# A hybrid decoder block on eight cores: chunk sums, conditioning loads and mixing-weight sums moved

**Profiler page.** One profiled execution on the slowest core, in us unless ns is written; L12 is line 12 of the kernel. 1 busy time (PEld: TensorE's weight loads), 2 busy tenths in 40 slices (PEclk: granted clock), 3 DMA queues, 4 the chain that ended last, 5 costly groups with the idle time before them and its releaser, 6 DMA issues.

```text
span 2282.0 us, 42858 instructions; the slowest of 8 cores (2275.0 to 2282.0 us)
## 1 busy us (share of the span) xinstructions
PE 2203.7 (97%) x13324; PEld 1276.7 (56%) x13324; DVE 1489.3 (65%) x2098; ACT 1054.1 (46%) x1871; POOL 823.4 (36%) x905
## 2 busy tenths in 40 slices
PE   4989999999998999999999999999999999999998
PEld 3545555555554888886666666644444444444443
DVE  4654256776777788887666666687666675565564
ACT  2552254656563433344444455478877871111111
POOL 0011197747532577764111111200000123444443
PEclk9999999999999999999999999999999999999999
DMA  9978546568867568648555554656656556444442
GB/s 260 257 230 239 152 153 188 141 163 220 217 157 196 175 153 155 144 150 266 178 178 167 171 185 153 210 192 171 159 132 166 172 176 214 177 167 184 167 165 111
DMA packets 127588, 411.59 MB, mean 180 GB/s; under 512 B 11268, under 2 KB 61572, under 8 KB 107400
## 3 DMA queue, kind: packets, MB, share of 16 engines
q1 hardware_dynamic: 104472, 315.51, 42.5%
q0 software_dynamic: 21168, 90.19, 17.9%
q10 hardware_dynamic: 1728, 3.15, 0.4%
HBM read 311.29 MB, written 154.14 MB: 204 GB/s over the span
## 4 chain that ended last, share of the span: by engine, by line
PE 87%; DMA 6%; DVE 3%; issue 2%; ACT 1%; POOL 1%; SPq 0%; DVEq 0%; ACTq 0%; POOLq 0%
PE ps L515 19%; PE ps L614 16%; PE ps L640 16%; PE ps L380 13%; PE ps L253 6%; PE ps L532 5%; PE ps L573 4%; DMA big<-x 3%; PE ps L539 2%; PE ps L447 1%; DMA big<-wmix 1%; DMA big<-hTd 1%; PE ps L406 1%; PE ps L421 1%; PE ps L586 1%
## 5 line engine op out<-in xcount | busy, mean ns | idle before, releaser
L515 PE MATMUL ps<-big 128*128 128x256 bf16 x4144 | 463.4, 273 | 6.5 <-DVE big L1157 4.5
L515 PEld LDWEIGHTS ps<-big 128*128 128x128 bf16 x4144 | 403.0, 98 | 66.7 <-issue 13.7
L614 PE MATMUL ps<-big 128*128 128x512 bf16 x1792 | 388.4, 379 | 3.7 <-DVE big L1610 1.5
L640 PE MATMUL ps<-big 128*128 128x512 bf16 x1792 | 387.4, 379 | 2.7 <-ACT big L730 1.6
L380 PE MATMUL ps<-big 128*128 128x512 bf16 x1536 | 361.4, 380 | 0.0
L614 PEld LDWEIGHTS ps<-big 128*128 128x128 bf16 x1792 | 174.6, 98 | 216.4 <-issue 7.7
L640 PEld LDWEIGHTS ps<-big 128*128 128x128 bf16 x1792 | 175.1, 98 | 214.8 <-issue 4.1
L380 PEld LDWEIGHTS ps<-big 128*128 128x128 bf16 x1536 | 143.3, 98 | 145.0 <-issue 3.5
L2036 POOL TENSOR_TENSOR big<-big 128x512 bf16<-128x512 f32 x64 | 85.1, 1330 | 348.9 <-DVE big L1215 348.6
L1355 DVE TENSOR_TENSOR big<-ps,big 128x384 f32<-128x384 f32 (+1 forms) x192 | 121.2, 632 | 135.3 <-PE ps L408 135.1
L253 PE MATMUL ps<-big 128*128 128x512 bf16 x768 | 174.3, 384 | 11.7 <-DVE big L1315 6.7
(11 more groups left out here) (187 smaller groups left out, 3264.0 us busy)
## 6 DMA issues: line engine op xcount, KB each, us to landing
big<-x SPq DMA_DIRECT2D x64, 512.0 KB, 7.4
fd<-big SPq DMA_DIRECT2D x128, 256.0 KB, 3.0
big<-fd SPq DMA_DIRECT2D x32, 1024.0 KB, 8.1
big<-wsd SPq DMA_DIRECT2D x34, 896.0 KB, 8.0
big<-hsd SPq DMA_DIRECT2D x14, 1792.0 KB, 11.7
big<-w_ada SPq DMA_DIRECT2D x24, 1024.0 KB, 9.2
wsd<-big POOLq DMA_DIRECT2D x20, 1024.0 KB, 10.4
x1s<-big SPq DMA_DIRECT2D x32, 512.0 KB, 4.0
```

Of the source, the lines that this page charges most:

```text
L515: mm = E.matmul(self.psf(b)[:, s * 256:(s + 1) * 256], lhsT=self.ws[tiles[s]][:, wi, k, :], rhs=h[:, hi, k, :], start=first and s == 0 and ...
L614: mm = E.matmul(self.psf(b), lhsT=self.w1t[q][:, wi, k, c * 128:(c + 1) * 128], rhs=h[hi][:, k, :], start=first and k == 0, stop=k == 3, s ...
L640: mm = E.matmul(self.psf(b), lhsT=rows[:, j, :], rhs=self.w2t[q][:, c, wi, :], start=first and j == 0, stop=j == 15, skip_group_check=True)
```

**Starting point.**

| | before |
|---|---|
| time, median of 3 runs | 2284.35 us (2284.04 to 2284.85) |
| time of the profiled execution | 2283.59 us |
| its span, slowest core (all cores) | 2282.0 us (2275.0 to 2282.0) |
| TensorE, matmul | 2203.7 us, 97% |
| VectorE | 1489.3 us, 65% |
| ScalarE | 1054.1 us, 46% |
| GpSimd | 823.4 us, 36% |

**Reference program.**

```python
# D_MODEL 1024, SEQ 4096, BATCH 8, 12 heads of 128 in 3 dilation groups (1, 4, 16), D_FF 4096
mod = (silu(c) @ w_ada + b_ada)[:, None, :]
shift1, scale1, gate1, shift2, scale2, gate2 = jnp.split(mod, 6, axis=-1)
h = rmsnorm(x, g_norm_mix) * (1.0 + scale1) + shift1
proj = h @ w_in
q, k, v, cb, cc, cx, g_a, g_b = jnp.split(proj, split_pts, axis=-1)
# windowed causal attention per dilation group, ALiBi, groups merged by their softmax denominators
y_attn = o_attn @ w_branch_attn
u = causal_short_conv(cc * cx, conv_w)          # three taps per channel
y_conv = (cb * u) @ w_branch_conv
merged = sigmoid(g_a + ba) * y_attn + sigmoid(g_b + bb) * y_conv
x = x + gate1 * (merged @ w_out)
h2 = rmsnorm(x, g_norm_mlp) * (1.0 + scale2) + shift2
x = x + gate2 * (square(relu(h2 @ w_mlp_in)) @ w_mlp_out)
return rmsnorm(x, g_norm_final)
```

**Change tried.**

- SyncE no longer issues the eight loads of w_ada; ScalarE issues them as its first instructions. SyncE waits for the sixth of them before it loads rows 4 to 7.
- The T sums of chunks 0 to 7 are made in chunks 4 to 8 of the front (`T_SUMS`). Their stores, and the store of the first chunk of hT, are issued after the last load of x.
- The third value weight is loaded after the first four units of the third chunk, not after the second chunk.
- Eight weight tiles are summed in the front, from an earlier chunk on, and twelve in the attention, one each 72/11 steps.
- In the convolution of the first chunk the first tap is made by ScalarE, not by GpSimd.
- The counts of the waits on the tile stores follow.

```diff
--- before.py
+++ after.py
@@ -22,15 +22,16 @@
 ROWB = 415 * 512
 LEAD = 18
 PAIRS = tuple((2 * q, 2) for q in range(8))
+T_SUMS = ((), (), (), (), (0,), (1, 2), (3, 4), (5, 6), (7,))
 NQ = 42
 PLAIN = ((1, 2), (0, 3))
 ORDER = ((2, 0, 1, 3), (3, 0, 1, 2))
 OUT = (('P1', 0), ('P2', 1), ('P6', 4), ('P5', 3), ('P7', 5), ('P3', 6), ('P4', 2))
 OUT_LAST = (('P1', 0), ('P5', 3), ('P2', 1), ('P6', 4), ('P7', 5), ('P3', 6), ('P4', 2))
 MIX = [(4608 + 1024 * m, i) for m in range(3) for i in range(4)] + [(7680 + 1024 * m, i) for i in range(4) for m in range(2)]
-EARLY = 5
-EARLY_LOAD = (11, 13, 15, 17, 19)
-EARLY_SUM = (14, 16, 18, 20, 22)
+EARLY = 8
+EARLY_LOAD = (8, 9, 10, 13, 14, 15, 18, 19)
+EARLY_SUM = (11, 12, 13, 16, 17, 18, 21, 22)
 TILES = (4, 8, 0, 5, 9, 1, 6, 10, 2, 7, 11, 3, 12, 13, 14, 15, 16, 17, 18, 19)
 
 
@@ -647,6 +648,10 @@
         sem, free = self.sem, self.free
 
 
+        for cg in range(4):
+            for h in range(2):
+                E.dma_start(out=self.wst[cg][:, 4 * h:4 * h + 4, :], in_=self.io['w_ada'][cg][:, 4 * h:4 * h + 4, :]
+                            ).then_inc(sem('wst%d' % (2 * cg + h)), 16)
         E.wait_ge(sem('small'), 80)
         E.activation(out=self.c_sig, in_=self.c_sb, func=AF.Sigmoid).then_inc(sem('cact'), 1)
         for i in range(4):
@@ -836,7 +841,7 @@
 
         j, g = HEADS[hi]
         if hi == 0:
-            E.wait_ge(self.sem('wsto0'), 32)
+            E.wait_ge(self.sem('wsto0'), 48)
         if hi >= 2:
             self.wait_free(E, ('sc', (hi - 2) * 16 + 15))
         E.dma_start(out=self.bias4[hi % 2], in_=self.io['abias'][4 * g + j]).then_inc(self.sem('bias%d' % (hi % 2)), 16)
@@ -893,6 +898,8 @@
 
     def act_conv(self, E, t, n):
         c, m = divmod(n, 3)
+        if m == 1:
+            self.act_tap0(E, c)
         if m:
             return
         b = self.wait_full(E, ('cc', t, c))
@@ -906,6 +913,15 @@
 
 
         self.wait_free(E, ('o', t, ('P3', 'P4')[n // 2], n % 2))
+
+    def act_tap0(self, E, c):
+
+        E.wait_ge(self.sem('head'), c + 1)
+        self.wait_free(E, ('cx', 0, c))
+        if c >= 2:
+            self.wait_free(E, ('cb', 0, c - 2))
+        E.activation(out=self.ub[c % 2], in_=self.z[:, 0:512], func=AF.Copy,
+                     scale=self.convw[:, c * 3:c * 3 + 1]).then_inc(self.sem('tap0'), 1)
 
     def act_square(self, E, t, n):
         i = (n + 2) % 4
@@ -1007,8 +1023,8 @@
                     self.dve_var(E, i)
                 if u % 2 == 1:
                     self.dve_v(E, c, u)
-                    if c < 8 and u < 8:
-                        self.dve_t_sum(E, c, u // 2)
+                if u < 4 * len(T_SUMS[c]):
+                    self.dve_t_sum(E, T_SUMS[c][u // 4], u % 4)
                 if self.early_sum(self.v_group(c, u), u):
                     self.dve_wsum(E, *self.early_sum(self.v_group(c, u), u))
                 if 2 <= u <= 5 and c < 6:
@@ -1319,7 +1335,7 @@
         b = self.wait_full(E, ('qk', hi, n))
         if n < 2 and hi == 0:
             E.wait_ge(self.sem('tst0'), 64)
-            E.wait_ge(self.sem('wsto2'), 16)
+            E.wait_ge(self.sem('wsto2'), 32)
         if n < 2 and hi == 1:
             self.wait_full(E, ('v', 8, 15))
         if n < 2 and hi >= 2:
@@ -1348,7 +1364,7 @@
         if gp % 16 == 0:
             E.wait_ge(self.sem('bias%d' % (hi % 2)), 16 * (hi // 2 + 1))
         if gp == 0:
-            E.wait_ge(self.sem('wsto1'), 32)
+            E.wait_ge(self.sem('wsto1'), 48)
         b = self.wait_full(E, ('sc', gp))
         if gp >= 3:
             E.wait_ge(self.sem('pt'), gp - 2)
@@ -1709,13 +1725,13 @@
         for c in range(9):
             for q in range(len(self.v_units(c)) // 4):
                 self.pool_v(E, c, 4 * q)
+                if c == 2 and q == 0:
+                    E.dma_start(out=self.wv[2], in_=io['wv'][2]).then_inc(sem('wv2'), 16)
                 g = self.v_group(c, 4 * q)
                 if g in EARLY_LOAD:
                     self.pool_wload(E, EARLY_LOAD.index(g))
                 if self.early_sum(g, 0):
                     self.pool_wstore(E, self.early_sum(g, 0)[0])
-            if c == 1:
-                E.dma_start(out=self.wv[2], in_=io['wv'][2]).then_inc(sem('wv2'), 16)
             if c == 4:
                 self.pool_wq(E, 0)
                 self.pool_wq(E, 1)
@@ -1737,7 +1753,7 @@
             if pm == 1 and hi + 2 < 12:
                 self.pool_wq(E, hi + 2)
             if gp == 0:
-                E.wait_ge(sem('wsto1'), 32)
+                E.wait_ge(sem('wsto1'), 48)
             for i in range(self.ada_done(gp), self.ada_done(gp + 1)):
                 self.pool_ada(E, *divmod(i, 15))
             for j in range(EARLY, 20):
@@ -1821,7 +1837,7 @@
 
     def sum_start(self, j):
 
-        return 73 + 72 * (j - EARLY) // 14
+        return 73 + 72 * (j - EARLY) // 11
 
     def wsum_of(self, j):
 
@@ -2008,7 +2024,7 @@
 
     def pool_conv(self, E, c):
         sem = self.sem
-        z, u, cr = self.z, self.ub[c % 2], self.carry[c]
+        z, cr = self.z, self.carry[c]
         if c == 0:
             self.wait_full(E, ('qk', 11, 15))
         else:
@@ -2016,11 +2032,6 @@
             E.wait_ge(sem('tap0'), c)
         E.memset(z[:, 0:2], 0.0).then_inc(sem('head'), 1)
         self.wait_free(E, ('cx', 0, c))
-        if c >= 2:
-            self.wait_free(E, ('cb', 0, c - 2))
-        E.wait_ge(sem('head'), c + 1)
-        E.tensor_scalar(out=u, in0=z[:, 0:512], scalar1=self.convw[:, c * 3:c * 3 + 1], scalar2=0.0, op0=ALU.mult,
-                        op1=ALU.add).then_inc(sem('tap0'), 1)
         E.tensor_copy(out=cr, in_=z[:, 512:514]).then_inc(sem('carry'), 1)
 
     def pool_gate(self, E, t, f):
@@ -2047,27 +2058,22 @@
             E.dma_start(out=out, in_=io[name]).then_inc(sem('small'), 16)
         for i in range(4):
             self.sp_row(E, i)
-        for cg in range(4):
-            for h in range(2):
-                E.dma_start(out=self.wst[cg][:, 4 * h:4 * h + 4, :], in_=io['w_ada'][cg][:, 4 * h:4 * h + 4, :]
-                            ).then_inc(sem('wst%d' % (2 * cg + h)), 16)
         for i in range(4, 8):
+            E.wait_ge(sem('wst5'), 16)
             self.sp_row(E, i)
-        for c in range(9):
-            if c < 6:
-                for i in range(4):
-                    self.sp_row(E, 4 * (c + 2) + i)
-            if c == 1:
-                for kp in range(4):
-                    self.wait_free(E, ('xT', 0, kp))
-                E.dma_start(out=io['hTd'], in_=self.h_chunk(0)).then_inc(sem('hTd'), 16)
-            if c:
-                E.wait_ge(sem('tsum'), 4 * c)
-                E.dma_start(out=io['hsd'][c - 1][:, 3:7], in_=self.tst[(c - 1) % 2]).then_inc(sem('tst%d' % ((c - 1) % 2)), 16)
-        self.wait_full(E, ('xT', 7, 3))
-        self.sp_adst(E, 0)
-        self.sp_brow(E, 0)
-        self.sp_brow(E, 1)
+        for i in range(8, 32):
+            self.sp_row(E, i)
+        for kp in range(4):
+            self.wait_free(E, ('xT', 0, kp))
+        E.dma_start(out=io['hTd'], in_=self.h_chunk(0)).then_inc(sem('hTd'), 16)
+        for c in range(8):
+            if c == 7:
+                self.wait_full(E, ('xT', 7, 3))
+                self.sp_adst(E, 0)
+                self.sp_brow(E, 0)
+                self.sp_brow(E, 1)
+            E.wait_ge(sem('tsum'), 4 * c + 4)
+            E.dma_start(out=io['hsd'][c][:, 3:7], in_=self.tst[c % 2]).then_inc(sem('tst%d' % (c % 2)), 16)
 
 
         self.sp_vt(E, 0)
```

**Estimate beforehand.** The prediction took TensorE as the bound, busy 2203.7 of 2282.0 us, so gains come only where it waits. Terms 5.5 + 0.5 + 1.5 + 0.5 - 1 = 7 us off 2284.35 gave about 2277 us, range 2270 to 2284.

**Effect.** Change in run time: +1.4%.

| | before | after |
|---|---|---|
| time, median of 5 runs each | 2284.04 us | 2316.61 us |
| time of the profiled execution | 2283.59 us | 2316.61 us |
| its span, slowest core (all cores) | 2282.0 us (2275.0 to 2282.0) | 2315.1 us (2302.2 to 2315.1) |
| TensorE, matmul | 2203.7 us | 2193.2 us |
| first value matmul | 50.12 us | 73.45 us |

The change makes the kernel slower: the ratio of after to before is 1.0145, with a 95% interval of 1.013 to 1.0161. Executions in which one die ran at a lower clock (one of the five after, at 2575.27 us) count in the medians of the table, but are left out of every ratio and comparison here; where that leaves few, their number is given.

What follows compares the result with a forecast made beforehand.

Steps and rivals of the forecast that it cites:

- The start moves little: Before the first value matmul: ScalarE issues w_ada some 4 us earlier but shares DMA engines with rows; gain 0.5 us.
- The way to the other side: Start and end of front: first modulation 5 us later, TensorE stalled 8 us, giving 2290 us; chance of slower 0.09.
- The end of the front: Last part before the attention: later third store and tight seventh T sum, mostly hidden by three spare banks; charge 1 us.
- The other term of the charge: End of the front: ScalarE waits for a third store issued about 7 us later, near 230 us; within the 1 us.
- 5.5 of the 6.7 us behind late rows of x come back: Front until 130 us: moving T sums, their stores and hTd's, and the third value weight later recovers about 5.5 us.
- The attention and the convolution: Attention: 12 tile sums on GpSimd, not 15, gain 1.5 us; convolution: first tap on ScalarE, gain 0.5 us.

**Why the prediction was wrong.**

The prediction was 2277 us, in a range of 2270 to 2284; 2316.61 us was measured. The main cause is the issue of w_ada by ScalarE at the start. Done alone on the kernel before it took the time from 2284.8 to 2305.8 us; undone in the full change it gave 17 us back. The small loads and first rows of x, which VectorE needs first, then shared the DMA engines with 8 MB of w_ada, and the first value matmul came 23.3 us later. The second cause is the first store of T sums, stuck behind the store of the first chunk of hT (hTd) while the earlier tile sums moved their data: with w_ada on SyncE, the hTd store moved behind the last T store took the loss from 14.7 to 3.2 us.

- **"The start moves little", a gain of 0.5 us.** This is the step that failed. The first value matmul moved from 50.12 to 73.45 us. The prediction saw that w_ada would share the DMA engines with rows 0 to 3, and priced it as if the last byte of w_ada set the start. What sets it is the first data that VectorE's stream needs: the small loads, then rows 0 to 3, and only then w_ada. On one queue they had gone ahead of w_ada. On two queues 12 KB took 17.9 us in place of 2.7, the fourth row was taken up at 45.14 us, and the sums of w_ada, 19 us of VectorE that had overlapped its loading, came behind it in one piece. From 5 to 29 us, when rows 0 to 3 were waiting in SyncE's queue and rows 4 to 7 not yet issued, ScalarE's queue moved 6.37 MB in 874 packets and SyncE's 1.25 MB in 900: about as many packets each, so the queue with the small packets got the smaller part. Three other cores show the same, 861 to 870 packets against 885 to 932. With w_ada on ScalarE but issued only once rows 0 to 3 had landed, the kernel took 2286.25 us, in one run. The Trainium skill, "DMA: Bandwidth & Descriptors", section "Issuing engines are not separate DMA queues", says that DMAs of all engines run on the same 16 DMA engines and interleave, and that several issuers save only the time to issue. This trace agrees as to the interleaving, by the packets above. What was saved in issue is 4.35 us (w_ada from 1.07 us, before from 5.42 us), what was lost in order is 23.3 us.
- **The way to the other side: 5 us later at the start, 8 us at the end of the front, 2290 us.** Both kinds of loss came, and both sizes were wrong: 23.3 us at the start and 20.0 us between there and the attention. It charged the start to rows 4 to 7, which were not what VectorE waited for: the run at 2286.25 us held them back in the same way.
- **The end of the front, a charge of 1 us.** This step failed too, in its place and its size. The prediction sought the tight buffer at the last T sums, and there VectorE did wait 7.13 us, of which TensorE saw 1.4 us. The costly one was the third sum. Its buffer waited for the first T store, which stood behind the hTd store in SyncE's queue and took 32 us from issue to release. VectorE stood 17.49 us and TensorE 16.46 us, and the clock was at half when it went on. The spare banks, which were to hide most of it, hid 1.0 us of this wait and 4.5 us of the 11.64 us behind a weight tile. The other term of the charge, a wait of ScalarE for the third store of a tile sum, did not come, though that store was issued at 265.87 us and not near 230.
- **5.5 of the 6.7 us behind late rows of x come back.** (The matmul at 50.12 us that the prediction names here is the first value matmul, not that of the q and k projections.) Right in mechanism and near in size: none of TensorE's waits behind late rows of x is left in the full change. With the T sums late and nothing else changed the kernel was 4.7 us faster, and from first value to first projection it took 187.3 us, not 191.6. With all but the T sums and w_ada changed, 7.1 us of these waits were there, so it is the T sums with their stores and the hTd store that made the rows late, not the third value weight.
- **The attention and the convolution, 2 us.** Right in direction, and under-sized. From the first projection to the end the full change takes 10.3 us less. The waits for GpSimd's row sums fell from 5.5 to 1.8 us and those in the convolution from 4.0 to 2.2 us, and the 1.0 us wait for hTd is gone; 6.5 us of the 10.3 are in these three. The 10.3 us compare the slowest cores; the mean of eight cores is 8.3 us. With T sums and w_ada as before 5.8 us were gained there and 5.3 us lost in the front, 4.4 of them behind one wait for a weight tile. How the gain divides between the tile sums and the first tap was not tried.

The parts do not add. The late T sums alone gain 4.7 us, the rest without w_ada costs 2.7 us, together a gain of 2.0, yet the change with w_ada as before costs 14.7 us. The 16.7 us between are the T stores and the tile sums meeting in one stretch with the DMA engines busy throughout; with the hTd store moved behind the last T store, 11.5 of them are gone. The issue of w_ada costs 21.0 us alone and 17.9 us on top of that, 32.6 us in all.

**What to carry to other kernels.**

When a large load moves to another engine's queue, ask what used to go ahead of it, not only when it itself will end: the small loads and first rows that the first busy engine needs lose their turn. Let the new issuer wait until they have landed; here that took 2305.8 us to 2286.25 us, in one run, which is still no gain over the 2284.8 us of the kernel before. And when a store is moved back to relieve DMA, look at which double buffer it frees and at what stands ahead of it in its queue, since one in-order engine can turn its latency into a stall of all: here 32 us from issue to release became 17.49 us of VectorE and 16.46 us of TensorE.

**What the runs showed of the hardware.**

A DMA share near 1 stood beside very different rates. Two stretches of 10 us (busy times and counts of the engines, granted clock, DMA share, GB/s), the first of the kernel with the T sums late alone, the second of the one with the hTd store behind the last T store:

```profile
152.00:162.00 10.00, 10.00 (x66) 5.82 (x64) 7.26 (x17) 8.29 (x17) 1.26 (x1) 1.00 1.00 175
```

```profile
145.00:155.00 10.00, 10.00 (x48) 5.54 (x47) 5.75 (x13) 1.69 (x3) 3.71 (x6) 1.00 1.02 306
```

So a share near 1 does not say how fast the data goes: 175 GB/s in the one and 306 in the other. The hTd store, 1 MB, took 8.2 us with the tile sums of the kernel before and 36.5 us with the earlier ones beside it. At the start of the full change, with w_ada and rows 0 to 3 both pending, two queues moved about as many packets each, 874 and 900 in 24 us, and so 6.37 and 1.25 MB. How the engines divide their time when stores, casts and loads meet, as beside the hTd store, is not settled by these runs.
